# Other tiles for the weight stores, copies' loads issued two blocks later, and another order of gates, products and sums in the tail

## The diff under test

No block is stored in the first tile; ten (U, V, AA, AB, WA) in the second, sixteen in the third; a block is cast until the tile in which it is stored, so there are 64 casts where there were 58. In the first three passes SyncE issues the load of block i + 6 two blocks later in its own order (`LAG`), behind the stores of the next two blocks. Some casts move to other places in GpSimd's order, and the first cast waits for the second block of x, not the third. In the first tile SyncE waits for ZA and U to be finished before the constants and the next x. In the tail the orders of ScalarE and VectorE differ.

```diff
+LAG = 2
     store_tiles = (
-        two(BLK_V) + two(BLK_AA),
-        two(BLK_WO) + two(BLK_WG) + two(BLK_Q) + two(BLK_AB),
-        two(BLK_F) + two(BLK_INP) + two(BLK_ZB) + two(BLK_ZA) + two(BLK_U) + two(BLK_WA) + two(BLK_WB),
+        [],
+        two(BLK_U) + two(BLK_V) + two(BLK_AA) + two(BLK_AB) + two(BLK_WA),
+        two(BLK_F) + two(BLK_WO) + two(BLK_INP) + two(BLK_WG) + two(BLK_Q) + two(BLK_ZB) + two(BLK_ZA) + two(BLK_WB),
     )
...
# ScalarE, tail
+            if not new:
+                for tb in range(NB):
+                    gate_tanh(g - 1, tb)
+                    if tb == 0:
                         x1_cast(g - 1, 3)
                         ev_x1(g - 1, 2)
+                    if tb == 1:
                         ev_x1(g - 1, 3)
+                    eg_square(g - 1, tb)
...
# VectorE, tail
             if not new:
-                last_gate(g - 1, 0)
-                last_gate(g - 1, 1)
-                last_product(g - 1, 0)
-                for tb in range(1, NB):
-                    if tb + 1 < NB:
-                        last_gate(g - 1, tb + 1)
+                for tb in range(NB):
+                    last_gate(g - 1, tb)
                     last_product(g - 1, tb)
-                    if tb + 1 < NB:
+                    if tb > 0:
                         last_sum(g - 1, tb - 1)
-                last_sum(g - 1, NB - 2)
...
# GpSimd
-        pool.wait_ge(d_x[2], 16)
+        pool.wait_ge(d_x[1], 16)
         cast_load(0)
...
-            casts_after(g, BLK_U)
             v_rsqrt(g, 0)
             o_rsqrt(g, 2)
             v_rsqrt(g, 1)
+            casts_after(g, BLK_U)
...
# SyncE
+                if g == 0 and blk in (BLK_U, BLK_V):
+                    b, n = fill[("ZA" if blk == BLK_U else "U", 0, 7)]
+                    sp.wait_ge(s_full[b], n)
...
-                if i + NSLOT < len(stream) and not is_cast(i + NSLOT):
-                    load_w(i + NSLOT)
+                while n_freed <= i - (LAG if g < len(store_tiles) else 0):
+                    if n_freed + NSLOT < len(stream) and not is_cast(n_freed + NSLOT):
+                        load_w(n_freed + NSLOT)
+                    n_freed += 1
                 i += 1
```

More of the change, by code:

```diff
@@ L648, in state_copy, with gate_tanh, eg_square @@
                 act.copy(out=Sbf[c % 2][:, :], in_=Sst[:, :]).then_inc(s_sbf, 1)
+        def gate_tanh(g, tb):
+            for half in range(2):
+                evac_done(("WG", g, tb, half))
+                gt = tmp[half][:, :] if g + 1 < NT else gate(tb, half)
+                act.activation(out=gt, in_=gt, func=AF.Tanh, scale=0.5).then_inc(s_gt, 1)
+        def eg_square(g, tb):
+            evac_done(("PL", g, tb, 0))
+            evac_done(("PL", g, tb, 1))
+            if tb == 0:
+                act.wait_ge(s_wosq, 8 * (g + 1))
+            else:
+                act.wait_ge(s_egsq, 4 * g + tb)
+            act.activation(out=junk[:, :], in_=wk[tb % 2][:, :], func=AF.Square,
+                           scale=1.0 / 32.0, accum_out=st_wg(tb, 0)).then_inc(s_egsq, 1)
         def o_square(g, c):
@@ L735, in _ @@
                 ev_x1(g - 1, 1)
-            if old:
+            if old and new:
                 for tb in range(NB + 1):
                     if tb < NB:
[L739 to L743, removed]
+                        gate_tanh(g - 1, tb)
+                    if tb == 0:
                         ev_x1(g - 1, 3)
                         last_decays(g)
-                    if tb == 0 and not new:
+                    if tb > 0:
+                        eg_square(g - 1, tb - 1)
+            if not new:
+                for tb in range(NB):
+                    gate_tanh(g - 1, tb)
+                    if tb == 0:
                         x1_cast(g - 1, 3)
                         ev_x1(g - 1, 2)
-                    if tb == 1 and not new:
+                    if tb == 1:
                         ev_x1(g - 1, 3)
[L751 to L759, removed]
+                    eg_square(g - 1, tb)
             if not new:
@@ L1225, in casts_after, with stored_in @@
                         cast_load(i)
-        def inp_stored(g):
-            return g < NT and is_stored(stream.index(BLK_INP, slot_start(g)))
+        def stored_in(g, blk):
+            return g < NT and is_stored(stream.index(blk, slot_start(g)))
         def load_p(g):
@@ L1280, in _ @@
                 casts_after(g, BLK_INP, (0,))
-            casts_after(g, BLK_F)
+            if not stored_in(g, BLK_F):
+                casts_after(g, BLK_F)
             if old:
@@ L1289, in _ @@
                     rsqrt(st_wo(tb, 3), st_wo(tb, 2), 1).then_inc(s_wor, 1)
+                if stored_in(g, BLK_F):
+                    casts_after(g, BLK_F)
                 casts_after(g, BLK_WO)
-                if not inp_stored(g):
+                if not stored_in(g, BLK_INP):
                     casts_after(g, BLK_INP)
@@ L1310, in _ @@
                                        op=ALU.add).then_inc(s_y, 1)
-                    if tb == 0 and inp_stored(g):
+                    if tb == 0 and stored_in(g, BLK_INP):
                         casts_after(g, BLK_INP)
@@ L1337, in _ @@
             casts_after(g, BLK_AB)
-            casts_after(g, BLK_WA)
+            if not stored_in(g, BLK_WA):
+                casts_after(g, BLK_WA)
             if g == 0:
@@ L1347, in _ @@
                                    op=ALU.add).then_inc(s_mg, 1)
-                if jo == 3:
+                if jo == 5 and stored_in(g, BLK_WA):
+                    casts_after(g, BLK_WA)
+                if jo == 5:
                     casts_after(g, BLK_WB, (0,))
@@ L1429, in _ @@
             sp.dma_start(out=dst, in_=src).then_inc(d_c, 16)
-        i = 0
+        i, n_freed = 0, 0
         for g in range(NT + 1):
```

## The program it belongs to

```python
h = rms_norm(x, g_pre)                              # x: (32, 2048, 1024) float32
u, v, z_a, q, f, inp, z_b, a_a, a_b = jnp.split(h @ w_in, SPLIT_POINTS, axis=-1)   # nine of width 1024
y_a = gmlp_spatial_gating(gelu(u), gelu(v), ln_g, ln_b, w_s, b_s)   # token mixing in chunks of 128
y_a = (y_a * silu(z_a)) @ w_branch_a
forget = lb + (1 - lb) * sigmoid(f)
o = hgrn2_chunked(silu(q) * 128 ** -0.5, 1 - forget, log(forget), inp)   # gated linear recurrence, 8 heads
y_b = (rms_norm(o, norm_g) * silu(z_b)) @ w_branch_b
merged = sigmoid(a_a) * y_a + sigmoid(a_b) * y_b
x = x + rms_norm(merged @ w_out, g_post)
e = p @ w_ple
x = x + rms_norm(e * sigmoid(x @ w_ple_gate + b), g_ple)
```

## Baseline

| | |
|---|---|
| time, median of 3 runs | 3204.37 us (3202.14 to 3217.41) |
| the profiled execution | 3187.79 us, span of its slowest core 3186.3 us |
| TensorE busy | 3111.7 us (98%) |
| VectorE, ScalarE, GpSimd busy | 57%, 50%, 22% |
| casts (58 of 1 MB written) and p: queue q0 | 65.80 MB, 12.7% of the 16 engines' span |
| all other transfers: queue q1 | 559.24 MB, 58.3% |
| copies' loads, median to landing | 358 of them, 6.7 us |
| stores of weights, median to landing | 26 of them, 13.8 us |
| TensorE waits for DMA of weights before 820 us | 17.5 + 4.3 us for casts, 11.4 + 6.1 us for copies |

### One profiled run, no edit

The page is one execution under the profiler, slowest core; times in us unless marked ns, Lnnn a source line. Parts: engine busy times, 40 slices in busy tenths (PEclk is TensorE's granted clock), DMA queues, the critical chain, the costliest instruction groups (busy, mean ns, idle before and its releaser), DMA issues.

```text
span 3186.3 us, 55120 instructions; the slowest of 8 cores (3165.2 to 3186.3 us)
## 1 busy us (share of the span) xinstructions
PE 3111.7 (98%) x17025; PEld 1497.0 (47%) x17025; DVE 1825.4 (57%) x2941; ACT 1598.7 (50%) x3445; POOL 715.0 (22%) x821
## 2 busy tenths in 40 slices
PE   6999999899999999999999999999999999999997
PEld 3544544445444454544445444454444445444453
DVE  3554554565655656556665655656556665556654
ACT  5545455265453654536455453654536455453652
POOL 1232112131222212222131222212222131222213
PEclk9999999999999999999999999999999999999999
DMA  9999878866676666768666676667667667676661
GB/s 188 200 190 207 200 199 217 225 207 217 196 219 197 190 187 189 213 194 230 193 170 212 189 228 192 193 184 201 202 205 227 173 183 215 192 229 192 175 201 67
DMA packets 311180, 628.57 MB, mean 197 GB/s; under 512 B 226544, under 2 KB 226800, under 8 KB 254320
## 3 DMA queue, kind: packets, MB, share of 16 engines
q1 hardware_dynamic: 299952, 559.24, 58.3%
q0 software_dynamic: 10944, 65.80, 12.7%
HBM read 576.48 MB, written 60.82 MB: 200 GB/s over the span
## 4 chain that ended last, share of the span: by engine, by line
PE 88%; DMA 9%; issue 1%; DVE 1%; ACT 1%; POOL 0%; SPq 0%; DVEq 0%; ACTq 0%; POOLq 0%
PE ps_PB L298 50%; PE ps_PB L310 32%; DMA s_wslot<-wblk 4%; DMA wsc<-s_wslot 3%; DMA s_wslot<-wsc 1%; PE ps_PB L462 1%; PE ps_PB L395 1%; PE ps_PB L369 1%; PE ps_PB L385 1%; PE ps_PB L387 1%; PE ps_PB L351 0%; PE ps_PB L353 0%; PE ps_PB L317 0%; DMA s_X<-x 0%; DVE s_A L905 0%
## 5 line engine op out<-in xcount | busy, mean ns | idle before, releaser
L298 PE MATMUL ps_PB<-s_hT,s_wslot 128*128 128x512 bf16 x6144 | 1370.9, 380 | 15.9 <-DMA s_wslot<-wsc 11.4
L298 PEld LDWEIGHTS ps_PB<-s_hT,s_wslot 128*128 128x128 bf16 x6144 | 592.9, 98 | 698.8 <-issue 21.8
L310 PE MATMUL ps_PB<-s_wslot,s_hT 128*128 128x512 bf16 x3072 | 692.3, 381 | 17.4 <-DMA s_wslot<-wblk 12.9
L310 PEld LDWEIGHTS ps_PB<-s_wslot,s_hT 128*128 128x128 bf16 x3072 | 296.6, 98 | 361.3 <-issue 25.3
L697 ACT ACTIVATE s_A<-ps_PB 128x512 f32<-128x512 f32 x128 | 76.4, 597 | 505.9 <-PE ps_PB L298 504.8
L1209 POOL TENSOR_TENSOR s_stat<-s_stat,s_neghalf 128x1 f32<-128x1 f32 (+2 forms) x275 | 275.1, 1000 | 46.0 <-POOL s_stat L1260 12.8
L945 DVE TENSOR_TENSOR s_Am<-ps_PB,s_trim 128x512 bf16<-128x512 f32 x128 | 82.4, 686 | 328.2 <-PE ps_PB L353 328.2
L310 PE MATMUL ps_PB<-s_wslot,s_vx 128*128 128x512 bf16 x1024 | 244.4, 382 | 5.3 <-DMA s_wslot<-wblk 4.1
L310 PE MATMUL ps_PB<-s_wslot,s_gz 128*128 128x512 bf16 x1024 | 225.6, 381 | 4.9 <-DMA s_wslot<-wsc 3.5
L298 PE MATMUL ps_PB<-s_gz,s_wslot 128*128 128x512 bf16 x1024 | 224.6, 379 | 0.0
L298 PE MATMUL ps_PB<-s_A,s_wslot 128*128 128x512 bf16 x1024 | 224.1, 379 | 0.0
(11 more groups left out here) (113 smaller groups left out, 3838.4 us busy)
## 6 DMA issues: line engine op xcount, KB each, us to landing
s_wslot<-wsc SPq DMA_DIRECT2D x358, 1024.0 KB, 6.7
s_X<-x SPq DMA_DIRECT2D x128, 512.0 KB, 8.1
s_wslot<-wblk POOLq DMA_DIRECT2D x58, 1024.0 KB, 24.3
y<-s_X SPq DMA_DIRECT2D x64, 512.0 KB, 11.0
wsc<-s_wslot SPq DMA_DIRECT2D x26, 1024.0 KB, 13.8
s_pT<-p POOLq DMA_DIRECT2D x16, 256.0 KB, 8.7
s_vx<-s_hx SPq DMA_TRANSPOSE x52, 5.3
s_KTr<-s_KF SPq DMA_TRANSPOSE x52, 4.1
```

The costliest lines, as they stand in the source:

```text
L298: m = pe.matmul(PB[b][:, :], w[:, kc, cb * 128:(cb + 1) * 128], rhs[:, kc, :], start=kc == 0, stop=kc == 7)
L310: m = pe.matmul(PB[b][:, :], lhs[:, kc, tb * 128:(tb + 1) * 128], w[:, kc, :], start=kc == 0, stop=kc == 7)
```

## Timing with the edit

Run time stayed within half a per cent, up by 0.44%.

The changed kernel takes 3216.74 us where the one before takes 3208.55 us beside it (medians of 20 runs each); the ratio is 1.0044, with a 95% interval of 1.0023 to 1.0065. In some runs of either kernel the cores of one die show a lower granted clock and take longer, so every ratio in this text leaves those runs out, while the two medians have them in. I had forecast 3177 us and faster. The profiled execution of the changed kernel took 3212.02 us, with a span of 3210.4 us. That of before (3187.79 us) was 21 us under the median above, so the difference of the two profiles, 24 us, is more than the change costs.

What follows compares the result with a forecast made beforehand. TensorE was taken to bound the kernel, busy without a gap from 1000 us on; 3204.4 less 22 (second and third tile), 4 (tail) and 1 (start) made 3177 us, 8 in 10 between 3152 and 3204.

Steps and rivals of the forecast that it cites:

- forecast gain of 27 us: Whole kernel: 22 us from second and third tile, 4 from the tail, 1 from the start, off 3204.4 us.
- two thirds of the third tile's stalls: Third tile: TensorE's stalls, about 28 us with their clock, fall by two thirds as stores get two more blocks to land.
- 26 us of DMA work: Between 210 and 600 us: six more loads are casts, each 7.0 us of all 16 engines against a copy's 2.7.
- the 2.7 us that I took for a copy: DMA time of one copy, about 2.7 us by the rest of the traffic, set against 7.0 us for a cast.
- gain of about 22 us: Second tile 0 to 8 us, third tile 14 to 20; no more than about half of 44 us comes back.
- Tail, 4 us: Tail: each product goes ahead of the next gate, TensorE loses two short waits, the end comes about 4 us earlier.
- Start, 1 us: Start of the kernel: the earlier first cast gives 1 us.
- The strongest way to the other side: Second half of second tile: overfull DMA makes casts late and lowers TensorE's clock; 3225 us, chance of slower 0.11.

## Looking back

### Why the prediction was wrong

The main cause of the loss is the lag of two blocks, by which SyncE issues copies' loads later: it put the loads of V behind loads of x that wait for stores of y. The changed kernel is 1.0044 of the one before; with the lag set to 0 and all else of the change kept it is 1.0003 (0.9991 to 1.0014; two earlier times on another chip made 1.0015), and the lag alone, put into the kernel before, makes that 1.0049. Of the forecast gain of 27 us the 5.5 us of start and tail came, and the new tiles and the new orders cost the slowest core about as much. A tile is counted below from its first product with WB to the next tile's. Point by point:

- **That the lag would give back two thirds of the third tile's stalls: wrong in sign, and this is the step that failed.** I saw that SyncE waited for each block's store before it issued the next (11.4 us for one block), and read the lag as more time for the store. That much is so: with the lag alone in the kernel before, SyncE waits 44.9 us for stores of weights where it waited 117.8, and TensorE's wait of 10.5 us behind that chain is gone. I didn't follow what else the lag moves in SyncE's order. With it SyncE waits 51.0 us for stores of y where it waited 12.6, and TensorE 29.3 us for copies where it waited 16.4. A copy that is issued two blocks later passes behind whatever stands between. For V that is four loads of the next x, which wait for the stores of y: in the changed kernel V's first copy went out at 551.01 us, right behind x, with TensorE then waiting 8.7 us for V on the slowest core. With the x loads of the third tile alone put behind V's copies, and the lag kept, the ratio fell to 1.0018 (1.0008 to 1.0027, on another chip), and the third tile from 246.0 to 235.4 us; without the lag it is 232.6, and 218.0 in the kernel before. So most of the lag's harm is this order. The Trainium skill, in "PSUM — Partial Sum Buffer", Engine vs sequencer instructions, calls the queues of ScalarE, VectorE and GpSimd strict FIFO. The trace shows GpSimd so (with the new tiles alone, its adds stood 25.6 us behind one store), and SyncE too: V's copy went out 0.2 us after the last of the x loads.
- **That six more casts would add about 26 us of DMA work, and moved stores eleven more, to 379 us between 210 and 600: right in size, in part by luck.** Measured are 1.02 x 190 + 0.94 x 200 = 382 us, share times window. But the 2.7 us that I took for a copy come from no row: the total of its queue, 58.3% of 3186.3 us for 559 MB, makes 3.5 us for 1 MB, and the extra work of six casts then 21 us. By the two profiles the queue of the casts rose by 41 us (12.7% to 13.9% of the span) and the other fell by 18, so the six casts cost about 23 us. The Trainium skill, in "DMA: Bandwidth & Descriptors", Issuing engines are not separate DMA queues, says that transfers of all issuing engines run on the same 16 DMA engines; the trace agrees, with a share of 1.02, which is full, from 210 to 400 us, where GpSimd's casts and SyncE's stores overlap.
- **That the new tiles would still leave a gain of about 22 us: wrong.** The work is not spread evenly. The second half of the second tile has sixteen casts and ten stores, and in the first half of the third pass TensorE waits 12.0 and 13.3 us for casts; all waits for casts of the slowest core come to 38.6 us (10.9 on the same core before). With the lag at 0 the slowest core is level with that of the kernel before although start and tail give 2.9 + 2.6 us, so tiles and GpSimd's order together cost it about as much as those give. They cost the mean of the eight cores more: second and third tile together take 443.1 us where they took 430.2, and the mean core ends at 3181.3 us where it ended at 3174.3; the time counts only the slowest. The sum over 390 us hid that the changed kernel has a stretch of full DMA from about 200 to 500 us (a share of 1.00 to 1.02), followed by a slack that came too late (0.54 from 580 to 620).
- **That GpSimd's order is of no account: wrong, and I had no term for it.** The new tiles alone, under the old order, make the kernel 1.0046: GpSimd waits 100.0 us for stores, and its sums come late to TensorE. The whole change without the new tiles and without the lag leaves the new order, the start and the tail; its ratio is 1.0039 (1.0014 to 1.0064; 1.0015 by the four of its nine times in which no pair of cores was late), and the longest of cores 4 to 7 ends 6.1 us later than before. In its trace the first of two casts leaves 26 us later than it did; that this is the cause is argued from there and not shown by a run. Each costs without the other; together they come out nearly level.
- **Tail, 4 us: 2.6.** From the start of the last WB to the end it was 64.8 us and is 62.2. The second product starts earlier and TensorE's two waits, of 1.1 and 1.2 us, are gone. The rest is lost, by the trace, where the sum of the second block stands ahead of the last gate; VectorE of the changed kernel, tail:

```profile
3194.13 3.29 DVE L902 SCALAR_TENSOR_TENSOR s_X<-s_A,s_stat,s_X 128x1024 f32<-128x1024 f32 x1 [0.40 <-POOL s_stat L1215]
3197.34 1.27 DVE L884 TENSOR_TENSOR s_KF<-ps_PB,s_bg_b 128x512 f32<-128x512 f32 x2
...
3203.51 1.28 DVE L902 SCALAR_TENSOR_TENSOR s_X<-s_A,s_stat,s_X 128x1024 f32<-128x1024 f32 x1 [0.91 <-POOL s_stat L1215]
```

  That sum took 3.29 us and not 1.28, and the gate began at 3197.34, 1.7 us after TensorE's last product with WG.
- **Start, 1 us: 2.9.** The first WB begins at 181.4 us as a mean of the cores, and began at 184.3. What part of this is the earlier first cast and what the waits of SyncE in the first tile was not separated.
- **The strongest way to the other side**, that ten stores beside sixteen casts overfill the DMA and 26 us of work stand on the path, is what the waits for casts in the third pass show, but its price for the slowest core is about what start and tail give back and not 26 us. The way that the time in fact took, late copies, was not among those I named.

What stays open: the last 3 us of the lag (235.4 against 232.6 in the third tile) were not traced to an instruction, GpSimd's new order was never changed alone, and the price of the six casts apart from that order was not measured. The whole change and the one without its lag were never timed on the same chip; on both chips the kernel before stood beside them. With the changed order and lag the second and third tile together take 450.7 us with 58 casts in the old tiles and 459.7 with 64, but four stores stand elsewhere too.

### What to carry to other kernels

When an issue is moved back in an in-order queue, list every instruction that it passes behind and what each of those waits for; here two blocks of lag put a weight load behind loads of x that waited for stores of y, and that cost more than was won by breaking the chain of stores. When loads and stores are moved between tiles, sum the DMA's work over the stretch between the moment it fills up and the moment it falls idle, not over the whole region, and move the issuing engine's order with it. Parts of one change that fit each other can't be priced one by one: the new tiles cost 10.4 us alone, the new orders with start and tail 6.1, the lag 15.8, and all together 16.4. And look at the mean core beside the slowest: without the lag the change looked free by the slowest core, while the mean core took 7 us longer.

### What the runs showed of the hardware

A VectorE sum that takes 1.28 us by itself took 3.29 us when it began at 3194.13, beside a GpSimd product of the same size that ran from 3193.98 for 2.35 us; each reads two large operands from SBUF. GpSimd, timeline of the changed kernel's tail:

```profile
3189.82 3.28 POOL L1308 TENSOR_TENSOR s_A<-s_wk,s_gple_b 128x1024 f32<-128x1024 f32 x1 [0.66 <-DVE s_wk L896]
...
3193.98 2.35 POOL L1308 TENSOR_TENSOR s_A<-s_wk,s_gple_b 128x1024 f32<-128x1024 f32 x1
```

The product that began at 3189.82, 0.22 us after a sum of VectorE, took 3.28 us and not 2.35. In both cases the later one is the longer. The Trainium skill, in "SBUF — State Buffer", SBUF: two separate sides, says of the port pair that VectorE and GpSimd share that whichever starts first, a GpSimd operation or a VectorE operation with two SBUF inputs, holds it for its whole instruction and the other blocks; the trace agrees in both directions. And the same stores of 1 MB of weights landed in a median of 13.8 us before and of 25.9 in the changed kernel, with the DMA engines' share at 0.96 and 0.80 in the second and third tile before, and at 1.02 and 0.94 in the changed kernel.
